# Attention keys stored without their norm, which moves into the scale of the softmax exponential

## The edit

Key tiles are now copied to bf16 as they come from the projection, without gain or norm, in the same piece as their square. Their sum of squares is taken with the squares as the weights and one column of ones, four matmuls of one column each, so that it comes out with the keys on the partitions (128 x 4). Logarithm and exponential work on that small tile, and the score's exponential takes it as its scale for each key. Query tiles are multiplied by one column that holds query gain x key gain x 1/sqrt(128). Query tiles keep their old places in the order.

```diff
--- before.py
+++ after.py
@@ -96,10 +96,10 @@
         chunk = []
         if u < len(units):
             k = ("kq", b, 0) + units[u]
-            chunk += [("mm", k), ("sq", k)]
+            chunk += [("mm", k), ("sq", k)] + ([("kqn", k)] if units[u][0] == 0 else [])
         if u > 0:
             k = ("kq", b, 0) + units[u - 1]
-            chunk += [("ss", k), ("rln", k), ("rs", k), ("kqn", k)]
+            chunk += [("ss", k), ("rln", k), ("rs", k)] + ([("kqn", k)] if units[u - 1][0] == 1 else [])
         out.append(chunk + decay.get(u, []))
     return out
 
@@ -118,7 +118,11 @@
 
     def unit(which, T):
         k = ("kq", b, h + 1, which, T)
-        add(k, [(0, [("sq", k)]), (2, [("ss", k), ("rln", k)]), (3, [("rs", k), ("kqn", k)])])
+        if which == 0:
+
+            add(k, [(0, [("sq", k), ("kqn", k)]), (2, [("ss", k), ("rln", k), ("rs", k)])])
+        else:
+            add(k, [(0, [("sq", k)]), (2, [("ss", k), ("rln", k)]), (3, [("rs", k), ("kqn", k)])])
 
     for T in range(4):
         k = (b, h, T)
@@ -470,7 +474,8 @@
             take(step, "sq", next_of("sq", (0, 1)), end)
         elif kind == "rln":
             end = k if k[0] == "kq" else k[:3] + (1,) + k[3:]
-            take(step, "tmp", next_of("tmp01", (0, 1)), ("kqn", end))
+            if k[0] != "kq" or k[3] == 1:
+                take(step, "tmp", next_of("tmp01", (0, 1)), ("kqn", end))
         elif kind == "xlln":
             take(step, "tmp", next_of("tmp23", (2, 3)), ("yxa", k + (1,)))
         elif kind == "lfadd":
@@ -529,6 +534,7 @@
         s_y = [semaphore(f"dy{i}") for i in range(4)]
         s_gt, s_wf = semaphore("dgt"), semaphore("dwf")
         s_consta, s_constb = semaphore("dconstA"), semaphore("dconstB")
+        s_rawcols = semaphore("s_rawcols")
         s_ones, s_ident = semaphore("s_ones"), semaphore("s_ident")
 
         def at(kind, what):
@@ -561,7 +567,9 @@
         mneg_bf = sb("mneg_bf", [128, 128], BF16)
         ones_bf = sb("ones_bf", [128, 128], BF16)
         rows = sb("rows", [38, 128], F32)
-        cols = sb("cols", [128, 38], F32)
+        cols = sb("cols", [128, 39], F32)
+
+        key_scale = sb("key_scale", [128, 2 * NT], F32)
         fb_b = sb("fb_b", [128, 8], F32)
 
         Q0 = sb("Q0", [128, 2048], BF16)
@@ -608,6 +616,9 @@
         def kq_tile(b, which, h):
             s = 2 * (h % 2) + which
             return regions[(b + 1) % 2][:, s * 2048:(s + 1) * 2048]
+
+        def key_scales(h, T):
+            return key_scale[:, (h % 2) * NT + T * 4:(h % 2) * NT + T * 4 + 4]
 
         def xq_tile(hx):
             c0 = 8192 + (hx % 2) * 4096
@@ -813,6 +824,13 @@
                     e.wait_ge(s_ones, 2)
                     for tile in tiles:
                         e.wait_ge(*at(*tile))
+                    if k[0] == "kq" and k[3] == 0:
+                        for i in range(4):
+                            m = nc.tensor.matmul(bank[place[step]][:, i:i + 1],
+                                                 lhsT=sqs[place[tiles[0]]][:, i * 128:(i + 1) * 128],
+                                                 rhs=ones_bf[:, 0:1], start=True, stop=True)
+                        m.then_inc(sem["ss"], 1)
+                        continue
                     group(bank[place[step]][:, 0:n], [(ones_bf[:], sqs[place[tile]][:, 0:n]) for tile in tiles],
                           sem["ss"])
                 elif kind == "tr":
@@ -972,12 +990,23 @@
                     e.wait_ge(*at("ss", k))
                     if free:
                         e.wait_ge(*at(*free))
+                    if k[0] == "kq" and k[3] == 0:
+                        _, b, h, _, T = k
+                        if h >= 2 or b:
+                            e.wait_ge(*at("exp", (b, h - 2, 39) if h >= 2 else (b - 1, h + 6, 39)))
+                        act(out=key_scales(h, T), in_=bank[place[("ss", k)]][:, 0:4], func=AF.Ln, scale=1.0 / 128,
+                            bias=EPS).then_inc(sem["rln"], 1)
+                        continue
                     act(out=tmps[place[step]][:, 0:n], in_=bank[place[("ss", k)]][:, 0:n], func=AF.Ln,
                         scale=1.0 / 128 if k[0] == "kq" else 1.0 / 256, bias=EPS).then_inc(sem["rln"], 1)
                 elif kind == "rs":
                     n = NMEM if k[0] == "mk" else 512
+                    e.wait_ge(*at("rln", k))
+                    if k[0] == "kq" and k[3] == 0:
+                        t = key_scales(k[2], k[4])
+                        act(out=t, in_=t, func=AF.Exp, scale=-0.5).then_inc(sem["rs"], 1)
+                        continue
                     t = tmp_of("rln", k)
-                    e.wait_ge(*at("rln", k))
                     act(out=t[:, 0:n], in_=t[:, 0:n], func=AF.Exp, scale=-0.5).then_inc(sem["rs"], 1)
                 elif kind == "exp":
                     b, h, i = k
@@ -985,10 +1014,11 @@
                     c0 = max(j - 4 * qb, 0) * 128
                     e.wait_ge(*at("bias", b))
                     e.wait_ge(*at("qk", k))
+                    e.wait_ge(*at("rs", ("kq", b, h, 0, j // 4)))
                     if free:
                         e.wait_ge(*at(*free))
                     act(out=pbs[place[step]][:, c0:512], in_=bank[place[("qk", k)]][:, c0:512], func=AF.Exp,
-                        scale=SCALE_FOX, bias=bias_all[:, i, h:h + 1]).then_inc(sem["exp"], 1)
+                        scale=key_scales(h, j // 4)[:, j % 4:j % 4 + 1], bias=bias_all[:, i, h:h + 1]).then_inc(sem["exp"], 1)
                 elif kind == "ocp":
                     b, h, qb = k
                     e.wait_ge(*at("pv", (b, h, FOX_BLOCKS.index((qb, 4 * qb + 3)))))
@@ -1072,7 +1102,11 @@
                     e.wait_ge(s_constb, N_CONSTB)
                     nc.vector.tensor_copy(out=mneg_bf[:], in_=mneg32).then_inc(s_ident, 1)
                     e.wait_ge(*at("cols", 0))
-                    nc.vector.tensor_copy(out=cols[:], in_=bank[5][:, 0:38]).then_inc(sem["colsev"], 1)
+                    nc.vector.tensor_copy(out=cols[:, 0:38], in_=bank[5][:, 0:38]).then_inc(s_rawcols, 1)
+
+                    e.wait_ge(s_rawcols, 1)
+                    nc.vector.scalar_tensor_tensor(out=cols[:, 38:39], in0=col(32), scalar=SCALE_FOX, in1=col(33),
+                                                   op0=ALU.mult, op1=ALU.mult).then_inc(sem["colsev"], 1)
                 elif kind == "lfadd":
                     e.wait_ge(*at("wf", (k, NT - 1)))
                     e.wait_ge(s_constb, N_CONSTB)
@@ -1109,7 +1143,7 @@
                     if what == "kq":
                         _, b, h, which, T = k
                         r = ("rln", k)
-                        dst, g, n = kq_tile(b, which, h)[:, tcols(T)], col(33 if which == 0 else 32), 512
+                        dst, g, n = kq_tile(b, which, h)[:, tcols(T)], col(38), 512
                         if h >= 2:
                             e.wait_ge(*at("qk", (b, h - 2, 39)))
                         elif b:
@@ -1128,6 +1162,12 @@
                             e.wait_ge(*at("xqk", (b, hx - 2, 3, 1)))
                         else:
                             e.wait_ge(*at("mm", ("proj", "fox", b, 7, 3)))
+                    if what == "kq" and which == 0:
+
+                        e.wait_ge(*at("mm", k))
+                        e.wait_ge(*at("sq", k))
+                        nc.vector.tensor_copy(out=dst, in_=bank[place[("mm", k)]]).then_inc(sem["kqn"], 1)
+                        continue
                     e.wait_ge(sem["rs"], nth[("rs", r[1])])
                     nc.vector.scalar_tensor_tensor(out=dst, in0=bank[place[("mm", k)]][:, 0:n], scalar=g,
                                                    in1=tmps[place[r]][:, 0:n], op0=ALU.mult, op1=ALU.mult).then_inc(
```

## The program it belongs to

```python
def rms_norm(x, g):
    y = x * lax.rsqrt(jnp.mean(x * x, axis=-1, keepdims=True) + EPS)
    return y * g

fq = rms_norm(fq.reshape(b, s, FOX_HEADS, FOX_HEAD_DIM), fox_q_g)   # 8 heads of 128
fk = rms_norm(fk.reshape(b, s, FOX_HEADS, FOX_HEAD_DIM), fox_k_g)
# forgetting_attention: c is the cumulative sum of log_f over the sequence
logits = jnp.einsum('bhqd,bhkd->bhqk', qb, kh) / math.sqrt(hd)
logits = logits + cb[..., None] - c[:, :, None, :]
logits = jnp.where(mask, logits, -jnp.inf)
p = jax.nn.softmax(logits, axis=-1)
out = jnp.einsum('bhqk,bhkd->bhqd', p, vh)
```

## Where the time went without the edit

| what | value |
|---|---|
| time, 3 runs | 3262.79, 3424.16, 3765.27 us (median 3424.16) |
| profiled execution, its own time | 3263.3 us |
| its span (slowest core; all cores) | 3261.7 us (3243.8 to 3261.7) |
| granted TensorE clock, mean of a core | 0.979 to 0.985 |
| TensorE busy | 3064.4 us, 94% |
| ScalarE busy | 1335.7 us, 41% |
| VectorE busy | 1239.4 us, 38% |
| GpSimd busy | 222.5 us, 7% |
| chain that ended last | TensorE 84%, DMA 6%, VectorE 4%, issue 3%, ScalarE 2% |

### Profiler output for the unedited kernel

The page is one execution under the profiler, slowest core; times in us unless marked ns, Lnnn a source line. Parts: engine busy times, 40 slices in busy tenths (PEclk is TensorE's granted clock), DMA queues, the critical chain, the costliest instruction groups (busy, mean ns, idle before and its releaser), DMA issues.

```text
span 3261.7 us, 43895 instructions; the slowest of 8 cores (3243.8 to 3261.7 us)
## 1 busy us (share of the span) xinstructions
PE 3064.4 (94%) x14808; PEld 1425.5 (44%) x15106; DVE 1239.4 (38%) x1655; ACT 1335.7 (41%) x2278; POOL 222.5 (7%) x269
## 2 busy tenths in 40 slices
PE   7999999999999899989989989999999998999999
PEld 3444444444444344434434444444444444444444
DVE  3456655523343422122114556555233434221111
ACT  5666666414361333035205656664143613330110
POOL 0000000001000011011000000000010000110110
PEclk9999999999999999999989999999999999999999
DMA  7312101135412768796543121011354118576853
GB/s 166 59 19 28 20 1 20 20 39 85 59 20 33 173 102 129 128 163 117 110 94 40 14 33 20 1 20 20 39 83 60 21 27 175 103 129 132 121 73 107
DMA packets 271527, 228.67 MB, mean 70 GB/s; under 512 B 9258, under 2 KB 241360, under 8 KB 271312
## 3 DMA queue, kind: packets, MB, share of 16 engines
q0 software_dynamic: 236688, 136.35, 33.2%
q1 hardware_dynamic: 33696, 89.14, 8.2%
q10 hardware_dynamic: 928, 0.35, 0.1%
HBM read 328.59 MB, written 33.55 MB: 111 GB/s over the span
## 4 chain that ended last, share of the span: by engine, by line
PE 84%; DMA 6%; DVE 4%; issue 3%; ACT 2%; SPq 0%; DVEq 0%; POOL 0%; ACTq 0%; POOLq 0%
PE bank L803 65%; PE bank_tr L803 5%; PE bank L871 3%; PE bank L873 3%; PE bank L856 3%; PE bank L716 3%; DMA xt<-x 2%; DMA W<-w_in 1%; DMA out<-Q 1%; DMA out<-xt 1%; DVE tmp L1209 1%; DVE R L1132 1%; PE bank_tr L823 1%; DVE u L1194 1%; PE bank_tr L716 1%
## 5 line engine op out<-in xcount | busy, mean ns | idle before, releaser
L803 PE MATMUL bank<-R,W 128*128 128x512 bf16 x4306 | 1032.5, 380 | 16.6 <-ACT tmp L1036 9.3
L803 PEld LDWEIGHTS bank<-R,W 128*128 128x128 bf16 x4424 | 429.7, 98 | 511.3 <-issue 17.0
L990 ACT ACTIVATE pb<-bank,bias_all 128x512 bf16<-128x512 f32 (+3 forms) x640 | 396.9, 623 | 331.5 <-PE bank L860 192.4
L803 PE MATMUL bank<-VYC,W 128*128 128x512 bf16 (+1 forms) x1576 | 361.1, 370 | 1.4
L803 PE MATMUL bank<-R,VYC 128*128 128x512 bf16 x1444 | 327.3, 379 | 2.9 <-ACT tmp L1036 1.4
L1242 DVE TENSOR_TENSOR VYC<-bank,tmp 128x512 bf16<-128x512 f32 x176 | 121.7, 692 | 478.4 <-PE bank L803 393.9
L1002 ACT ACTIVATE tmp<-bank 128x512 f32<-128x512 f32 x192 | 114.6, 597 | 459.9 <-PE bank L803 459.7
L1036 ACT ACTIVATE tmp<-bank 128x512 f32<-128x512 f32 x176 | 104.6, 597 | 458.6 <-PE bank L803 458.3
L803 PE MATMUL bank<-W,R 128*128 128x512 bf16 x996 | 238.4, 391 | 45.9 <-DMA W<-w_in 23.8
L871 PE MATMUL bank<-pb,VYC 128*128 128x512 bf16 (+3 forms) x623 | 219.6, 353 | 41.8 <-DVE tmp L1141 30.6
L803 PEld LDWEIGHTS bank<-VYC,W 128*128 128x128 bf16 x1600 | 156.6, 98 | 176.8
(11 more groups left out here) (116 smaller groups left out, 2820.6 us busy)
## 6 DMA issues: line engine op xcount, KB each, us to landing
xt<-x SPq DMA_DIRECT2D x64, 512.0 KB, 6.9
W<-w_in POOLq DMA_DIRECT2D x64, 512.0 KB, 6.7
VYC<-w_ffn_in POOLq DMA_DIRECT2D x46, 512.0 KB, 11.8
W<-w_ffn_in POOLq DMA_DIRECT2D x42, 512.0 KB, 9.8
out<-xt SPq DMA_DIRECT2D x32, 512.0 KB, 6.5
Q<-out SPq DMA_DIRECT2D x64, 256.0 KB, 3.3
out<-Q SPq DMA_DIRECT2D x64, 256.0 KB, 3.1
W<-w_ffn_out POOLq DMA_DIRECT2D x22, 512.0 KB, 7.4
```

Of the source, the lines that this page charges most:

```text
L803: m = nc.tensor.matmul(out, lhsT=l, rhs=r, start=(i == 0), stop=(i == len(pairs) - 1))
L990: act(out=pbs[place[step]][:, c0:512], in_=bank[place[("qk", k)]][:, c0:512], func=AF.Exp, scale=SCALE_FOX, bias=bias_all[:, i, h:h + 1]). ...
```

## Measured

The kernel needs nearly the same time, 0.39% less.

The changed kernel takes 0.9961 of the time of the kernel before, 95% interval 0.9945 to 0.9977: about 13 us of 3263 us, less than half of the 27 us that were forecast. Its profiled execution took 3255.9 us.

What follows compares the result with a forecast made beforehand. The prediction took TensorE, busy 94% of the span, to bound the kernel. Its terms, 7 + 15 + 5 = 27 us off 3263, gave about 3237 us, 8 times in 10 between 3205 and 3268.

Steps and rivals of the forecast that it cites:

- TensorE's saved columns: On TensorE, dropping the 512-column sum of squares gives back 0.11 us for each of 64 key tiles, 7 us.
- The key's half of the bank waits: TensorE waits 29.6 us for banks freed by the key and query eviction line; the key half, about 15 us, goes.
- Row-sum copies behind a stalled key: VectorE idling for ScalarE's exponential holds up row-sum copies, for which TensorE waits 30.6 us; half the stalls gone gives 5 us.
- ScalarE's work: On ScalarE, two 512-column passes per key tile (0.62 us for the second) shrink to four columns; not on the path.
- The strongest way to the other side: Early copy stalls VectorE, delaying row-sum copies and convolution taps; 30.6 us doubles, 29.6 us stays: about 3287 us. No separate chance.

## Afterwards

### Why the prediction was wrong

The forecast was a gain of 27 us: 7 us of TensorE's saved columns, 15 us of waits for banks that hold key tiles, and 5 us of waits for row-sum copies. The direction and the first term were right; the second and third terms, 20 of the 27 us, were mis-sized, and two smaller sources were not in the sum. That the time still lies in the stated range says little, because the largest term is nearly all missing.

**The main cause of the measured 0.9961.** The changed kernel was about 13 us faster, from three places. The largest is TensorE's narrower sum of squares, 5 to 6 us inside the attention (first score matmul to last row-sum matmul of a sequence; the time lost there to a granted clock below full is taken off and called half clock). With the 512-column matmul put back, the two attentions grew by 5.6 us without half clock, to the length they had before the change (986.4 against 985.9 us), and the kernel took 0.9994 of the time before. The two first heads, where nothing is there to fill TensorE's time, got 2.2 us shorter each, because a key's chain of square, sum, logarithm, exponential and eviction got shorter: 0.8 us of it is the eviction's earlier place, 0.1 to 0.2 us the sum, and the rest, which would be the narrow logarithm and exponential, was not tested alone. And the attention lost 27.9 us to half clock instead of 32.1 us, for a cause left open below. What is not in it is a gain from early evictions in the attention, which had been counted as the largest part.

**TensorE's saved columns: 7 us forecast, right.** The price came from matmuls of 8 columns with weights of their own elsewhere in the trace of the kernel before, and the one-column matmuls cost the same: four take 0.10 us, against 0.22 us for the wide one.

**The key's half of the bank waits: 15 us forecast, 1.6 us measured.** This step failed. The profile puts 29.6 us of TensorE's waits on one line of VectorE, which evicts keys and queries alike, and the forecast halved it. The timeline of before answers the question: keys and queries are evicted in turn, so each wait can be matched with the eviction that ended just ahead of it. 27.3 us of 29.5 us are a query's (21.2 us of them in 14 waits for the last query of a head), and the 2.3 us of the keys all lie in the two first heads. With the key's eviction put back behind its exponential, the attentions kept their length (504.4 and 504.3 us against 503.9 and 504.8 us) and only the first heads grew, by 0.8 us each. With the queries evicted early too, the waits fell from 25 to 1 us and the time to 0.9812 of that before.

The end of a head shows why. VectorE's work and TensorE's there in the kernel before (start, us, engine, line, work, in brackets the idle time and its releaser):

```profile
310.89 0.69 DVE L1194 TENSOR_TENSOR u<-bank,tmp 128x512 f32<-128x512 f32 x1 [3.19 <-PE bank L803]
...
312.41 1.60 DVE L1209 SCALAR_TENSOR_TENSOR tmp<-u,cols,tmp 128x512 f32<-128x512 f32 x2
313.94 0.68 DVE L1141 COPY tmp<-bank 128x512 f32<-128x512 f32 x1
314.72 1.75 DVE L1146 RECIPROCAL tmp<-tmp 128x256 f32<-128x256 f32 x1
314.87 0.38 PE L871 MATMUL bank<-pb,VYC 128*128 128x512 bf16 x1 [2.10 <-DVE tmp L1141]
...
316.39 0.65 DVE L1132 SCALAR_TENSOR_TENSOR R<-bank_tr,cols,tmp 128x512 bf16<-128x512 f32 x1
...
317.30 1.87 PE L803 MATMUL bank_tr<-R 128*128 128x512 bf16 x4 [1.67 <-DVE R L1132]
```

The last query's eviction (L1132) stands in VectorE's order behind the row-sum copy and a reciprocal of 1.75 us; TensorE needs its bank for the next head's first key and waits 1.67 us. No key's eviction stands there.

**Row-sum copies behind a stalled key: 5 us forecast, none measured.** The forecast held VectorE's idle time before key evictions to be what delays the row-sum copies, for which TensorE waits 30.6 us, and put 5 us on it without a working. The wait was 31.0 us after the change. The lines above show what delays the copy (L1141): it is queued behind the convolution's multiplications and multiply-adds (L1194 to L1209), and VectorE is busy, not idle, while TensorE waits 2.10 us. VectorE began that work when TensorE's projection for it ended, after standing idle 3.19 us for it, so a VectorE that is free earlier only waits longer. All 14 waits of the kernel before look like this; after the change VectorE is idle 8.2 to 8.7 us ahead of the same work, and the wait is as long. Nor did the idle time before the key's eviction go: it was 53.7 us in the first sequence's attention of the changed kernel, now mostly for the square, and 57.2 us with the eviction put back.

**Not in the sum: ScalarE's exponentials.** The forecast let ScalarE's work shrink. It did not: 640 exponentials with a scale for each key take 450.7 us in place of 396.9 us, as much as the 64 narrow logarithms and exponentials saved (0.83 us each). With a constant scale ScalarE was 49 us less busy, but the attention at equal clock only 1.8 us shorter and the kernel at 0.9947 (0.9933 to 0.9961). So this price explains at most some 5 of the 14 missing microseconds.

**The strongest way to the other side** (the early copy makes VectorE stand still for the projection and delays the row-sum copies) did not happen: VectorE did stand idle, 25 us before one form of the key's eviction in 400 us, but TensorE's wait for row-sum copies stayed at 31 us.

**Left open.** The half-clock time went down by 4.2 us for the change, but single cores of the changed kernel show 11.9 to 15.4 us for the same attention. With the wide sum of squares put back, the four cores that were read stood at 15.4 us in each sequence, so part of it may belong to the narrow sum. Whether the change caused it, or the moment at which the stalls fall, was not separated.

### What to carry to other kernels

A wait that the profile puts on a line is not yet a wait for the tile you change: where one line serves two kinds of tile, match each wait in the timeline with the instruction that ended just ahead of it before you share it out. Idle time of a helper engine is no cause by itself; look at what that engine does during the bottleneck's wait, and when that work could have begun. Here it was work queued ahead of the copy that could not begin before the bottleneck's own matmuls had ended. And a scalar that becomes a column has a price for each instruction, to be multiplied by all the instructions that use it.

### What the runs showed of the hardware

The stall at the end of a head costs more than its own length, because the granted clock of TensorE falls behind it. Windows of the kernel before around the head's end shown above (granted clock in the third column from the right):

```profile
310.00:317.00 7.00, 3.48 (x19) 1.47 (x18) 5.62 (x8) 3.02 (x6) 0.00 (x0) 1.00 0.61 76
317.00:320.00 3.00, 2.70 (x9) 1.26 (x10) 2.83 (x4) 0.00 (x0) 0.00 (x0) 0.51 0.00 0
321.00:324.00 3.00, 3.00 (x18) 1.55 (x17) 2.00 (x2) 2.73 (x5) 0.00 (x0) 1.00 0.00 0
```

TensorE waits 2.10 and then 1.67 us with little work between, and its next matmuls run at a granted clock of 0.51, which is the lower of its two levels, 1.2 GHz, until it is back at 2.4 GHz. When query tiles too are copied out of their banks early, in the piece of their square, the wait of 2.10 us is still there and the second is gone; the clock stays:

```profile
299.55 0.38 PE L889 MATMUL bank<-pb,VYC 128*128 128x512 bf16 x1 [2.10 <-DVE tmp L1181]
```

```profile
285.00:299.00 14.00, 12.34 (x69) 6.00 (x69) 4.50 (x8) 9.39 (x17) 1.75 (x2) 1.00 0.60 75
299.00:302.00 3.00, 2.45 (x15) 1.37 (x16) 2.90 (x4) 0.58 (x2) 0.00 (x0) 1.00 0.00 0
```

In the two attentions of a core that kernel was 25.5 us shorter at equal clock, about the length of the waits that went, and lost 23.9 us less to half clock. The other thing not expected was the price of 89 ns for a scale column in each 512-column exponential (776 against 687 ns).
